# A prompt's recurrent gates, decays and scans moved from the sample's up projection to its down projection

## The diff under test

- TensorE: gates of chunks 0 and 1 stay in the up projection; those of chunks 2 and 3 (8 matmuls) come after `down(1)`, in banks 6, 7 and 4, 5. y is projected in two parts (after `down(0)` and after the gates), u and v together after `down(3)`, the spatial gate after `down(4)`, and the sums for the spatial norm lie inside `down(5)`.
- ScalarE: the decays of chunks 0 and 1 (exp, sqrt), and the gates of chunks 2 and 3 (tanh), leave the up projection. The squares of the decays go from ScalarE to VectorE.
- VectorE: inputs, scans and sums of chunks 0 and 1 leave the up projection. The product with the square root, which GpSimd did for chunks 0 and 1, is now VectorE's.
- The order of the weight loads follows.

```diff
@@ -322,8 +322,8 @@
...
     wdn0 = wdn_d[0]
-    wseq += [wdn0, wdn_d[1], win_d[2], win_d[3], wdn_d[2], wdn_d[3], win_d[4], win_d[5], wdn_d[4], wdn_d[5], win_d[6], win_d[7]]
-    wseq += [wdn_d[m] for m in range(6, 12)] + [wout_d[m] for m in range(4)] + [wdn_d[m] for m in range(12, 16)]
+    wseq += [wdn0, wdn_d[1], win_d[2], wdn_d[2], wdn_d[3], win_d[3]] + [wdn_d[m] for m in range(4, 8)]
+    wseq += [win_d[m] for m in range(4, 8)] + [wdn_d[m] for m in range(8, 12)] + [wout_d[m] for m in range(4)] + [wdn_d[m] for m in range(12, 16)]
...
@@ -383,34 +383,18 @@
...
-        side = Side()
-
-        def prompt():
-            for c in range(2):
-                yield from side.until(27 + c)
-                for d in range(2):
-                    s = ls_p[2 * c + d]
-                    pool.wait_ge(*a_sqrt.at(("p", c, d)))
-                    pool.wait_ge(*v_lru.at(("p", c, d, "ix")))
-                    pool.tensor_tensor(out=s[:, 2, :], in0=s[:, 1, :], in1=s[:, 2, :], op=ALU.mult).then_inc(
-                        *g_b.up(("p", c, d)))
-
-        side.gen = prompt()
         for j in range(NUP):
             use((1 if j >= 2 else 0) + (4 if j == 3 else 0) + (1 if j in (5, 6) else 0))
-            side.step()
             if j in ON_POOL:
                 pool.wait_ge(*v_tap.at((j, 1, 1)))
                 pool.wait_ge(*a_silu.at(j))
...
                     *g_shid.up(j))
-            side.step()
-        side.rest()
         for m in range(NDOWN):
             use(2, NSLOT2 - 1)
-            if m < 3:
-                use(2, NSLOT2 - 1)
-            if m == 5:
+            if m < 2:
+                use(1, NSLOT2 - 1)
+            if m == 3 or m == 5:
                 use(4, NSLOT2 - 1)
         for j in range(NUP):
             use(1, NSLOT2 - 1)
@@ -718,14 +702,17 @@
             for m in range(4):
                 yield from side.until(11 + m)
                 pproj("xr", p_xr, a_xr, m, 6 + m % 2)
-            for c in range(4):
+            for c in range(2):
                 for d in range(2):
-                    yield from side.until((17, 20, 32, 34)[c] + d)
-                    pe.wait_ge(*a_cast.at(("p", c)))
-                    for i, kind in enumerate("ri"):
-                        bank(6 + i, (a_lru, ("p", c, d, kind)))
-                        pe.matmul(ps[:, 6 + i, :], lhsT=gw[:, d * 8 + 4 * i + c, :], rhs=xcb_p[:, c % 2, :], start=True,
-                                  stop=True).then_inc(*p_gate.up(("p", c, d, kind)))
+                    yield from side.until((17, 20)[c] + d)
+                    pgate(c, d, 6)
+
+        def pgate(c, d, b):
+            pe.wait_ge(*a_cast.at(("p", c)))
+            for i, kind in enumerate("ri"):
+                bank(b + i, (a_lru, ("p", c, d, kind)))
+                pe.matmul(ps[:, b + i, :], lhsT=gw[:, d * 8 + 4 * i + c, :], rhs=xcb_p[:, c % 2, :], start=True,
+                          stop=True).then_inc(*p_gate.up(("p", c, d, kind)))
 
...
-        def down(m):
+        def down(m, between=None):
...
             for t in (1, 0):
+                if t == 0 and between:
+                    between()
                 for k in range(NUP):
...
@@ -811,13 +800,20 @@
...
         down(0)
-        for m in range(4):
+        for m in range(2):
             pproj("y", p_y, a_gelu, m, 4 + m % 2)
         down(1)
+        for c in (2, 3):
+            for d in range(2):
+                pgate(c, d, 6 - 2 * d)
+        for m in range(2, 4):
+            pproj("y", p_y, a_gelu, m, 4 + m % 2)
+        down(2)
+        down(3)
         for m in range(4):
             pproj("u", p_u, a_gelu, m, 4 + m % 2)
-        sums_f(0)
-        down(2)
+        for m in range(2):
+            sums_f(m)
         lv = (take(), take())
...
-        down(3)
+        sums_f(2)
+        down(4)
         for g in range(4):
...
             ins.then_inc(*p_sgu.up(("p", g)))
-        sums_f(2)
-        down(4)
-        sums4("l", sql_p, 4)
-        sums4("s", gv_p, 5)
         sums_f(3)
-        down(5)
+        sums4("l", sql_p, 5)
+        down(5, lambda: sums4("s", gv_p, 4))
         sums_f(4)
...
-            for pair in range(2):
-                if pair == 1:
-                    for c in (2, 3):
-                        for d in range(2):
-                            yield from side.until(32 + 2 * (c % 2) + d)
-                            gates(c, d)
-                yield from side.until(side.n + 1 if pair == 0 else LAST)
...
-                for i in range(4):
-                    c, d = 2 * pair + i // 2, i % 2
-                    act.wait_ge(*a_lru.at(("p", c, d, "a")))
-                    act.activation(out=ls_p[i][:, 1, :], in_=ls_p[i][:, 0, :], func=AF.Square).then_inc(*a_asq.up(("p", c, d)))
-                yield
...
+        def gates(c, d):
+            s, dc = ls_p[2 * (c % 2) + d], d * 4 + c
+            b = 4 if c >= 2 and d == 1 else 6
+            if c >= 2:
+                act.wait_ge(*v_hs.at(("p", c - 2)))
+            if (c, d) == (1, 1):
+                act.wait_ge(*v_conv.at(("p", 3, "far")))
+            for i, kind in enumerate("ri"):
+                act.wait_ge(*p_gate.at(("p", c, d, kind)))
+                act.activation(out=s[:, 1 + i, :], in_=ps[:, b + i, :], func=AF.Tanh, bias=(hba, hbx)[i][:, dc:dc + 1],
+                               scale=0.5).then_inc(*a_lru.up(("p", c, d, kind)))
+
+        def decays(pair):
+            for i in range(4):
+                c, d = 2 * pair + i // 2, i % 2
+                s, dc = ls_p[i], d * 4 + c
+                act.wait_ge(*a_lru.at(("p", c, d, "r")))
+                act.activation(out=s[:, 0, :], in_=s[:, 1, :], func=AF.Exp, bias=lamh[:, dc:dc + 1],
+                               scale=lamh[:, dc:dc + 1]).then_inc(*a_lru.up(("p", c, d, "a")))
+            for i in range(4):
+                c, d = 2 * pair + i // 2, i % 2
+                act.wait_ge(*v_asq.at(("p", c, d)))
+                act.activation(out=ls_p[i][:, 1, :], in_=ls_p[i][:, 1, :], func=AF.Sqrt, bias=quart[:], scale=-0.25).then_inc(
+                    *a_sqrt.up(("p", c, d)))
...
-        for m in range(4):
-            if m >= 2:
-                act.wait_ge(*v_ol.at(("p", m - 2)))
+        decays(0)
+        act.wait_ge(*v_lru.at(("p", 1, 1, "ix")))
+        for m in range(2):
             pgelu("y", p_y, m, yg_p[:, m % 2, :])
+        for c in (2, 3):
+            for d in range(2):
+                gates(c, d)
+        for m in range(2, 4):
+            act.wait_ge(*v_ol.at(("p", m - 2)))
+            pgelu("y", p_y, m, yg_p[:, m % 2, :])
+        decays(1)
         act.wait_ge(*v_hs.at(("p", 3)))
-        sq_f(0)
-        for m in range(4):
-            pgelu("u", p_u, m, gu_p[:, m, :])
-        sq_f(1)
+        for m in range(3):
+            sq_f(m)
         for m in range(4):
             act.wait_ge(*v_ol.at(("p", m)))
             act.activation(out=sql_p[:, m, :], in_=ol_p[:, m, :], func=AF.Square).then_inc(*a_sq.up((("l", "p"), m)))
+        for m in range(4):
+            pgelu("u", p_u, m, gu_p[:, m, :])
         for n in range(4):
             pgelu("v", p_v, n, gv_p[:, n, :])
-        sq_f(2)
+        sq_f(3)
         for g in range(4):
             act.wait_ge(*v_os.at(("p", g)))
             act.wait_ge(*p_sgu.at(("p", 3)))
             act.activation(out=gv_p[:, g, :], in_=gu_p[:, g, :], func=AF.Square).then_inc(*a_sq.up((("s", "p"), g)))
-        sq_f(3)
-        rstd(("l", "p"), (("l", "p"), 3), ps[:, 4, :], 512.0)
-        rstd(("s", "p"), (("s", "p"), 3), ps[:, 5, :], 512.0)
+        rstd(("l", "p"), (("l", "p"), 3), ps[:, 5, :], 512.0)
+        rstd(("s", "p"), (("s", "p"), 3), ps[:, 4, :], 512.0)
         sq_f(4)
         sq_f(5)
...
             for c in range(4):
                 yield from side.until((13, 16, 19, 22)[c])
                 yield from conv(c)
-            for pair in range(2):
-                for i in range(2):
-                    yield from side.until((25, 26, LAST, LAST)[2 * pair + i])
-                    inputs(2 * pair + i)
-                for i in range(2):
-                    for d in range(2):
-                        yield from side.until(29 + 2 * i + d if pair == 0 else LAST)
-                        scans(2 * pair + i, d)
-                    yield
-                    summed(2 * pair + i)
...
+        def inputs(c):
+            for d in range(2):
+                s = ls_p[2 * (c % 2) + d]
+                dve.wait_ge(*a_lru.at(("p", c, d, "i")))
...
+        def squares(c):
+            for d in range(2):
+                s = ls_p[2 * (c % 2) + d]
+                dve.wait_ge(*a_lru.at(("p", c, d, "a")))
+                dve.tensor_tensor(out=s[:, 1, :], in0=s[:, 0, :], in1=s[:, 0, :], op=ALU.mult).then_inc(*v_asq.up(("p", c, d)))
...
+        def scans(c, d):
...
+            dve.wait_ge(*a_sqrt.at(("p", c, d)))
+            dve.wait_ge(*v_lru.at(("p", c, d, "ix")))
```

(75 more changed lines are left out.)

## What the kernel has to compute

```python
def rglru_direction(xc, h0, w_a, b_a, w_x, b_x, lam, reverse):
    ...
    r = jax.nn.sigmoid(jnp.einsum("bshi,hij->bshj", xh, w_a).reshape(bsz, n, LRU_WIDTH) + b_a)
    i = jax.nn.sigmoid(jnp.einsum("bshi,hij->bshj", xh, w_x).reshape(bsz, n, LRU_WIDTH) + b_x)
    log_a = -LRU_C * r * jax.nn.softplus(-lam)
    a = jnp.exp(log_a)
    b = jnp.sqrt(-jnp.expm1(2.0 * log_a)) * (i * xc)
    ...
    _, h = lax.associative_scan(_lin_combine, (a, b), axis=1, reverse=reverse)

def mixer(h, h0_fwd, h0_bwd, p):
    z = h @ p["w_in"]
    xr, yr, u, v = jnp.split(z, ...)
    xc = dw_conv(xr, p["lru_conv_w"], p["lru_conv_b"], LRU_CONV_LEFT)
    ...
    o_lru = jax.nn.gelu(yr) * (hf + hb)
    u = jax.nn.gelu(u)
    vc = jax.nn.gelu(v).reshape(bsz, n // CHUNK, CHUNK, SGU_GROUPS, SGU_GROUP_DIM)
    s = jnp.einsum("gpq,bnqgc->bnpgc", p["sgu_ws"], vc) + ...
    o_sgu = u * s.reshape(bsz, n, SGU_WIDTH)
    o = jnp.concatenate([rms_norm(o_lru, p["g_lru"]), rms_norm(o_sgu, p["g_sgu"])], axis=-1)
    return o @ p["w_out"], hf[:, -1], hb[:, 0]

def conv_ffn(h, p, grid):
    z = h @ p["ffn_up"]
    ... (depthwise conv of width 3) ...
    g, val = jnp.split(z, 2, axis=-1)
    return (jax.nn.silu(g) * val) @ p["ffn_down"]
```

## Baseline

| | us |
|---|---|
| Time before, median of 3 runs | 730.25 (729.32 to 730.42) |
| Span of the profiled execution, slowest core (6) | 729.2 |
| Spans of the cores | 721.4 to 729.2 |
| TensorE matmul busy | 605.3 (83%) |
| VectorE busy | 471.1 (65%) |
| ScalarE busy | 408.7 (56%) |
| GpSimd busy | 149.5 (21%) |

### Profiler output for the unedited kernel

The page is one execution under the profiler, slowest core; times in us unless marked ns, Lnnn a source line. Parts: engine busy times, 40 slices in busy tenths (PEclk is TensorE's granted clock), DMA queues, the critical chain, the costliest instruction groups (busy, mean ns, idle before and its releaser), DMA issues.

```text
span 729.2 us, 9484 instructions; the slowest of 8 cores (721.4 to 729.2 us)
## 1 busy us (share of the span) xinstructions
PE 605.3 (83%) x3047; PEld 275.2 (38%) x3100; DVE 471.1 (65%) x547; ACT 408.7 (56%) x507; POOL 149.5 (21%) x181
## 2 busy tenths in 40 slices
PE   0346696986359889899977999999999999999993
PEld 0122242463214334344433444446444444344441
DVE  1256979799596558969979988830234356789214
ACT  1447688977842578756595544723123467666311
POOL 2001000100100101222233210211001028875202
PEclk9769997998569999999999999999999999999997
DMA  8996812690994613973333344999438464999902
GB/s 183 227 220 170 140 23 37 90 171 1 212 204 162 116 29 59 154 136 58 59 59 58 58 84 69 203 170 169 87 58 149 83 116 87 222 211 170 177 2 115
DMA packets 23334, 87.45 MB, mean 120 GB/s; under 512 B 2805, under 2 KB 3061, under 8 KB 22264
## 3 DMA queue, kind: packets, MB, share of 16 engines
q0 software_dynamic: 18720, 63.58, 52.7%
q1 hardware_dynamic: 4568, 23.27, 9.3%
HBM read 144.11 MB, written 6.30 MB: 206 GB/s over the span
## 4 chain that ended last, share of the span: by engine, by line
PE 50%; DVE 17%; ACT 12%; issue 10%; DMA 10%; DVEq 1%; POOL 0%; ACTq 0%; POOLq 0%; SPq 0%
PE psum_all L751 14%; PE psum_all L800 11%; DMA sb_wring<-wada 8%; PE psum_all L896 5%; DVE ft_p L1661 3%; PE psum_all L882 3%; PE psum_all L684 2%; PE psum_all L738 2%; PE psum_all L561 2%; DVE ft_p L1664 2%; PE psum_all L859 2%; PE psum_all L546 2%; DVE ft L1600 2%; DMA x<-xs 2%; PE psum_all L509 2%
## 5 line engine op out<-in xcount | busy, mean ns | idle before, releaser
L751 PE MATMUL psum_all<-h,sb_wring 128*128 128x512 bf16 x753 | 172.2, 382 | 11.5 <-DVE ft L1603 6.4
L751 PEld LDWEIGHTS psum_all<-h,sb_wring 128*128 128x128 bf16 x768 | 74.7, 98 | 105.0 <-issue 20.5
L1211 ACT ACTIVATE ft<-psum_all,sb_pp 128x1024 f32<-128x1024 f32 x48 | 57.3, 1198 | 46.3 <-PE psum_all L751 46.3
L1600 DVE SCALAR_TENSOR_TENSOR ft<-psum_all,sb_pp,ft 128x1008 f32<-128x1008 f32 x48 | 60.6, 1262 | 24.4 <-ACT ft L1211 24.2
L1603 DVE SCALAR_TENSOR_TENSOR ft<-psum_all,sb_pp,ft 128x1008 f32<-128x1008 f32 x48 | 60.8, 1268 | 5.0
L800 PE MATMUL psum_all<-hid,sb_wring 128*128 128x512 bf16 x261 | 60.0, 385 | 1.0 <-DVE hid L1590 0.9
L467 PE MATMUL psum_all<-sb_csil,sb_wring 128*128 128x2 bf16 x384 | 11.9, 164 | 44.7 <-DMA sb_wring<-wada 33.5
L1661 DVE SCALAR_TENSOR_TENSOR ft_p<-psum_all,sb_pp,ft_p 128x510 f32<-128x510 f32 x48 | 35.7, 744 | 16.5 <-ACT ft_p L1272 16.5
L358 POOL DMA_DIRECT2D sb_wring<-wup x36 | 20.0, 556 | 122.9 <-PE psum_all L684 44.4
L882 PE MATMUL psum_all<-h_p,sb_wring 128*128 128x512 bf16 x188 | 42.2, 379 | 1.6 <-DVE ft_p L1664 1.4
L882 PE MATMUL psum_all<-h_p,wring 128*128 128x512 bf16 x188 | 42.0, 379 | 1.4 <-DVE ft_p L1664 1.2
(11 more groups left out here) (195 smaller groups left out, 1049.4 us busy)
## 6 DMA issues: line engine op xcount, KB each, us to landing
sb_wring<-wup POOLq DMA_DIRECT2D x36, 512.0 KB, 6.6
sb_wring<-wada POOLq DMA_DIRECT2D x24, 512.0 KB, 12.6
x<-xs SPq DMA_DIRECT2D x4, 2048.0 KB, 18.0
sb_wring<-wdn POOLq DMA_DIRECT2D x20, 384.0 KB, 8.6
sb_wring<-win POOLq DMA_DIRECT2D x13, 512.0 KB, 10.0
wring<-wup POOLq DMA_DIRECT2D x12, 512.0 KB, 7.8
wring<-wdn POOLq DMA_DIRECT2D x12, 384.0 KB, 12.0
xres<-xs SPq DMA_DIRECT2D x4, 1024.0 KB, 19.1
```

The lines of the kernel that those rows point to most:

```text
L751: ins = pe.matmul(ps[:, b + t, :], lhsT=wcol(s, k, h), rhs=h2[:, k, cols(t)], start=k == 0, stop=k == 7)
L1211: act.activation(out=ft[:, o, h, :], in_=wide(b), func=AF.Identity, bias=pp[:, pcols("fb", fc)], scale=pp[:, pcols("fw", 48 + fc)]).then_i ...
L1600: dve.scalar_tensor_tensor(out=sv[:, :, 1:64], in0=pv[:, :, 0:63], scalar=pp[:, pcols("fw", fc)], in1=sv[:, :, 1:64], op0=ALU.mult, op1=AL ...
```

## Forecast, written ahead of the run

TensorE was taken to wait for ScalarE and VectorE in the up projection and to be the limit itself in the down projection; 730.25 - 11.4 (waits, low clock) + 2.9 (gates) + 0.8 (clock) = 722.5 us, range 719.0 to 727.0.

## On the chip

Faster: a run takes 1.1% less time than it did.

| | us |
|---|---|
| Time after, median of 6 runs | 722.68 |
| Time before, median of 6 runs | 730.34 |
| Ratio | 0.9894, 95% interval 0.9879 to 0.9909 (7.7 us less) |
| Span of the profiled execution, slowest core (0) | 720.3 |
| Median span of the cores, die 0 and die 1 | 717.5 and 717.2 (before 725.0 and 724.4) |

One of the six executions before and two of the six after were slow ones, in which the cores of one die had a lower granted clock and longer spans; every ratio in this document leaves such executions out, and the medians of the others are 730.25 us before and 722.1 us after.

A forecast was written before the change was run, and what follows sets the result against it.

The forecast's parts named there:

- TensorE's idle time and low clock in the up projection: Second part of the sample's up projection: 9.8 us idle and 1.6 us at lower clock leave, 11.4 us off.
- What caused it: Up projection, 370 to 410 us: decays with table loads, then scans, inputs and late gates make TensorE idle 9.8 us.
- The wait of the gates in their new place: Before the next y projection: tanh about 0.6 us each, 4.6 us pass for 1.7 us of work, 2.9 us idle.
- The low clock behind it: After the moved gates in the down projection: half a repeat of the low clock adds 0.8 us.
- Decays and scans fit beside the down projection: Down projection: TensorE is the limit, each part takes 10.4 us, and first results are wanted two parts later.
- The rival forecast of 733 us: Down projection: TensorE waits one part (10.4 us) for late residual or reordered loads; 0.05 chance given for any slower kernel.
- The sum: Whole kernel: 730.25 - 11.4 + 2.9 + 0.8 = 722.5 us.

## Review

### Why the prediction was right

The main cause of the 7.7 us is that TensorE no longer waits in the second part of the sample's up projection. From the matmuls near 346 us to the start of the down projection it took 108.2 us before and 94.0 us after. Of these 14.2 us, 1.7 us are the eight gate matmuls, which only moved. The other 12.5 us were waits, restarts behind them and a lowered clock. All eight cores show the same 14.2 us. The down projection and what is woven into it gave part of it back: from its first matmul to the prompt's up projection it grew from 130.3 to 135.5 us on the profiled cores. Built up step by step, the change gave: the new order of the down projection alone, ratio 0.9991, not told from 1; with the late gates moved as well, 1.0026; with inputs and scans moved, 0.9964; with the decays too (the whole change), 0.9894.

Point by point:

- **TensorE's idle time and low clock in the up projection, forecast at 11.4 us.** It was 12.5 us. The forecast took 9.8 us of idle time from the busy columns and 1.6 us for matmuls at the lower clock. The trace has 9.5 us in eight waits that the kernel after has not (another 0.2 us of apparent idle time is a matmul without a record) and 1.7 us for the lower clock. What the forecast left out, about 1 us, is what each restart costs beside its wait: 16 matmuls that begin and end alone take 3.62 us, within a run they take 3.45 us, and 8 x 0.17 = 1.4 us by that estimate.
- **What caused it.** The forecast named decays with table loads, scans, inputs and late gates together. Three runs part them. With the decays alone put back, the stretch from near 346 us to the down projection grew by 5.3 us (ratio 0.9964 against 0.9894, 5.1 us): three times ScalarE loads a table and does four or five activations between two evictions (1.28 us for the load and 2.93 us for four exponentials), VectorE idles for it (2.69 and 2.90 us before two of its first taps), and TensorE waits 1.3 to 1.9 us. With inputs, scans and GpSimd's product put back as well the stretch grew by another 6.5 us: there VectorE has no idle time and delivers its taps late. Which of the three counts for how much is not shown. The late gates themselves held up little: with them alone moved, in the new order of the down projection, the stretch lost 2.5 us, of which 1.7 us are the gates' own matmuls, TensorE's waits went from 10.2 to 9.4 us, and the kernel took 731.65 against 729.93 us, as the gates' new place costs more. The wait of 2.90 us that stood in front of one of them was the backlog of the scans, seen through ScalarE: the first late tanh waited for VectorE's sum of the first scans. By that same wait the late gates could not have stayed in the up projection once the scans had left.
- **The wait of the gates in their new place, forecast at 2.9 us.** It was 4.78 - 1.73 = 3.05 us. The reckoning was sound: eight tanh 0.6 us apart, and the next projection needs the bank of the seventh.
- **The low clock behind it, forecast at 0.8 us as half a chance of 1.6.** The size of 1.6 us was right and the chance turned out too small for this kernel. The 16 matmuls behind the wait took 5.30 in place of 3.62 us, 1.7 us lost, and six of eight cores show a granted clock of 0.83 from 465 to 475 us. But the same block with the same waits ran at full clock on seven of eight cores when the decays stayed in the up projection, and on all eight when decays, inputs and scans stayed there. Why it came so unevenly is open. With the gates put between matmuls of a down part, wait and low clock were both gone and the kernel took 715.75 us (ratio 0.9825), 5.0 us less than after by the ratios.
- **Decays and scans fit beside the down projection.** They do. VectorE had the first residual done at 463.64 us, and TensorE wanted its bank at 475.19 us, 11.5 us later. None of TensorE's waits there ends with a weight load. The rival forecast of 733 us had TensorE wait the length of one down part (10.4 us) for the late residual or for the weight loads in their new order; neither cost anything. One wait for a table load, 0.6 us at the y projection before, turned into one of 0.7 us at the u projection.
- **The sum.** On a core that met the low clock behind the gates and nowhere else it is -12.5 + 3.05 + 1.7 + 0.4 = -7.3 us; the 0.4 us, which the forecast did not have, are the new order of the down projection (128.7 to 129.1 us on cores at full clock). The median spans of the two dies fell by 7.5 and 7.2 us, the measured median by 7.7 us. Between the two profiled cores it is 9.0 us, as that of before happened to lose 1.7 us more to a low clock behind the spatial gate. The forecast was 722.5 us, and 722.68 us was measured. Two terms, the 11.4 us off the up projection and the 0.8 us for the low clock, were each about 1 us too small and had opposite signs, so the closeness is partly luck.

On table loads the Trainium skill (ScalarE: Activation LUTs, section "What ACT_TABLE_LOAD costs") puts a switch of sets at about 2.66 us, a load of 1283 ns and a drain. The traces here agree on the load, 1.28 us, but not on the drain: the load begins 0.02 us after the activation before it ends and the next activation 0.01 us after the load, so a switch cost 1.3 us. The measurement decides. With the 2.66 us of the Trainium skill for the switch, the two evictions around the exponentials would by an estimate begin 6.7 us apart; they began 5.35 us apart.

### What to carry to other kernels

When a loop is fed by three engines in turn, work slipped between two evictions is free only while the evictions still come about as fast as the matmul engine fills their banks; here, around the exponentials, they came 5.35 us apart against 3.45 us. The profile names the last link (VectorE's tap), so look at whether that engine was itself idle before blaming it, and expect a wait to change its name rather than leave when a neighbour is moved. Short matmuls whose results must be evicted before the next can start belong between long runs of other matmuls, not in a block of their own.

### What the runs showed of the hardware

The granted clock fell behind short waits of TensorE, in some places always and in others not. In the up projection before, all eight cores show 0.92 from 390 to 412 us, where waits of 0.97 and 2.90 us stand; with the late gates alone moved it was again all eight, behind waits of 1.43 and 2.08 us. Behind the gate block in the down projection, whose waits are 2.2 us in sum and 1.4 us at the longest, six of eight cores show 0.83 from 465 to 475 us with the whole change; with the decays left in the up projection the same block, with the same waits, left seven of eight at 1.00, and with inputs and scans left there too all eight. Behind the spatial gate, where no wait exceeds 0.4 us, two of eight cores lost clock before and one of eight after.

What it costs can be read from the rows: eight matmuls behind the wait of 2.90 us took 3.29 us, 0.41 us each in place of 0.216, so they ran at the lower of the two levels (1.2 against 2.4 GHz), and 16 matmuls of which only part ran so took 5.30 us in place of 3.62. The Trainium skill (TensorE: Matmul & The Clock Gate, Part 1) says that the clock has these two levels and that the number of slow matmuls differs from run to run of one kernel. The traces agree with the two levels; no kernel was traced twice here, but cores of one execution differ in the same way. A low clock behind waits as short as those of the gate block is thus a chance, to be priced as one: about 1.7 us here each time it came.
